# Output projection of a hybrid decoder layer: the residual addition moved from VectorE into GpSimd's accumulating transfers

**Trace summary.** One profiled execution on the slowest core, in us unless ns is written; L12 is line 12 of the kernel. 1 busy time (PEld: TensorE's weight loads), 2 busy tenths in 40 slices (PEclk: granted clock), 3 DMA queues, 4 the chain that ended last, 5 costly groups with the idle time before them and its releaser, 6 DMA issues. The chain is left out here.

```text
span 4017.9 us, 53394 instructions; the slowest of 8 cores (3990.2 to 4017.9 us)
## 1 busy us (share of the span) xinstructions
PE 3688.9 (92%) x18479; PEld 1755.3 (44%) x18479; DVE 1858.6 (46%) x2578; ACT 1419.1 (35%) x2240; POOL 201.7 (5%) x132
## 2 busy tenths in 40 slices
PE   4999999999999999999599979967787999999997
PEld 1444444444444444444244456734233444444443
DVE  2344444445444444452656356745565333333332
ACT  1333333333333333332134456734442222223331
POOL 1000000000000000000100001054000000000001
PEclk8999999999999999999799989977888999999998
DMA  9521221211222222116356589777499521222211
GB/s 154 82 53 32 53 52 44 53 47 38 53 53 74 73 65 74 50 35 134 114 170 207 164 203 223 200 177 183 147 271 197 114 63 43 63 63 63 63 19 45
DMA packets 283793, 402.94 MB, mean 100 GB/s; under 512 B 54856, under 2 KB 181704, under 8 KB 279432
## 3 DMA queue, kind: packets, MB, share of 16 engines
q1 hardware_dynamic: 222144, 307.44, 25.9%
q0 software_dynamic: 61392, 92.10, 14.1%
HBM read 303.37 MB, written 137.63 MB: 110 GB/s over the span
## 5 line engine op out<-in xcount | busy, mean ns | idle before, releaser
L298 PE MATMUL f1pG<-f1hT,f1win 128*128 128x512 bf16 x2816 | 668.6, 380 | 32.7 <-DMA f1win<-ffn_w_in 31.9
L305 PE MATMUL f1pU<-f1hT,f1win 128*128 128x512 bf16 x2816 | 667.1, 380 | 0.0
L322 PE MATMUL f1pY<-f1act,f1wout 128*128 128x512 bf16 x2816 | 616.1, 380 | 6.2 <-ACT f1aq L333 5.1
L477 DVE TENSOR_TENSOR f1act<-f1sg,f1pU 128x512 bf16<-128x512 bf16 x352 | 241.5, 686 | 697.3 <-PE f1pU L305 542.2
L380 ACT ACTIVATE f1sg<-f1pG 128x512 bf16<-128x512 f32 x352 | 209.7, 596 | 670.4 <-PE f1pG L298 666.8
L298 PEld LDWEIGHTS f1pG<-f1hT,f1win 128*128 128x128 bf16 x2816 | 275.8, 98 | 368.4 <-issue 39.6
L322 PEld LDWEIGHTS f1pY<-f1act,f1wout 128*128 128x128 bf16 x2816 | 276.2, 98 | 341.0 <-issue 11.2
L305 PEld LDWEIGHTS f1pU<-f1hT,f1win 128*128 128x128 bf16 x2816 | 276.2, 98 | 334.3 <-issue 3.7
L477 DVE TENSOR_TENSOR f2act<-f2sg,f2pU 128x512 bf16<-128x512 bf16 x176 | 120.8, 686 | 452.3 <-PE f2pU L305 392.8
L322 PE MATMUL f2pY<-f2act,f2wout 128*128 128x512 bf16 x1408 | 306.3, 379 | 0.0
L305 PE MATMUL f2pU<-f2hT,f2win 128*128 128x512 bf16 x1232 | 291.0, 379 | 0.0
(11 more groups left out here) (211 smaller groups left out, 3894.7 us busy)
## 6 DMA issues: line engine op xcount, KB each, us to landing
f1xa<-xT SPq DMA_DIRECT2D x16, 2048.0 KB, 9.8
f1ysb<-xT POOLq DMA_DIRECT2D x15, 2048.0 KB, 16.2
qk<-ipsta SPq DMA_DIRECT2D x160, 128.0 KB, 2.0
h2T<-f1h2c SPq DMA_DIRECT2D x128, 128.0 KB, 1.7
iph<-h2T SPq DMA_DIRECT2D x16, 1024.0 KB, 6.7
opx<-x1T SPq DMA_DIRECT2D x8, 2048.0 KB, 14.5
x2T<-opysb SPq DMA_DIRECT2D x16, 1024.0 KB, 7.8
x1T<-f1ysb SPq DMA_DIRECT2D x7, 2048.0 KB, 6.6
```

Source lines behind the costliest of these rows:

```text
L298: ins = e.matmul(pG[m % 2][:], lhsT=win[:, c, f * 128:(f + 1) * 128], rhs=hrow(i, c), start=(c == 0), stop=(c == 7))
L305: ins = e.matmul(pU[m % 2][:], lhsT=win[:, c, DFF + f * 128:DFF + (f + 1) * 128], rhs=hrow(i, c), start=(c == 0), stop=(c == 7))
L322: ins = e.matmul(pY[m % 2][:], lhsT=wout[:, f, j * 128:(j + 1) * 128], rhs=act(f), start=(f == 0), stop=(f == NF - 1))
L477: e.tensor_tensor(out=act(f), in0=sg[m % 2][:], in1=pU[m % 2][:], op=ALU.mult).then_inc(dve_m, 1)
```

**Starting point.**

- busy time over the span: TensorE 3688.9 us (92%), VectorE 1858.6 us, ScalarE 1419.1 us, GpSimd 201.7 us
- matmuls of the output projection (L1611): first 2880.6 us, last 3033.9 us after the start
- GpSimd asks for the second FFN's weights (L118): from 3037.3 us
- first matmul of the second FFN: 3063.4 us
- transfers' share of 16 engines, 2860 to 2881 us: 0.54
- 2935 to 2979 us, 2979 to 3038 us (output projection): 0.91, 0.85
- 3064 to 3122 us (first tile of the second FFN): 1.09

**Reference program.**

```python
def rms_norm(x, g):
    xf = x.astype(jnp.float32)
    y = xf * lax.rsqrt(jnp.mean(xf * xf, axis=-1, keepdims=True) + NORM_EPS)
    return (y * g.astype(jnp.float32)).astype(x.dtype)

def reference(x, ...):          # x: (4, 8192, 1024) float32
    x = x + 0.5 * rms_norm(swiglu(rms_norm(x, ffn1_pre_g), ffn1_w_in, ffn1_w_out), ffn1_post_g)
    ...                         # attention and state-space halves of the mixer
    mixed = jnp.concatenate([attn, ssm], axis=-1) @ w_mix_out
    x = x + rms_norm(mixed, mix_post_g)                      # the output projection
    x = x + 0.5 * rms_norm(swiglu(rms_norm(x, ffn2_pre_g), ffn2_w_in, ffn2_w_out), ffn2_post_g)
    return x
```

**Patch.** The results of `norm` are sent to x1T by GpSimd's transfers with addition, so x1T itself becomes the sum. The x tiles are no longer loaded, VectorE no longer adds, x2T is gone, and the second FFN reads x1T. SyncE's queue has only the loads of catT and the early load of the first tile for the second FFN. On GpSimd's queue the stores of tiles 0 to 5 come ahead of the first two weight blocks, tile 6 after them, and tile 7 between the third and the fourth block. `opfree` keeps the addresses of the other buffers as they were.

```diff
-                xb = [S("opx%d" % i, [128, 8, T], F32) for i in range(2)]
+                S("opfree", [128, 16, T], F32)
...
-                def add(e, ti, c):
-                    y = ysb[ti % NYS][:, c, :]
-                    if c == 0:
-                        e.wait_ge(s_x[ti % 2], 16 * nload(ti))
-                    e.wait_ge(dve_m, 8 * ti + c + 1)
-                    e.tensor_tensor(out=y, in0=y, in1=xb[ti % 2][:, c, :], op=ALU.add).then_inc(dve_a, 1)
+                def store(e, ti):
+
+                    sl = ti % NYS
+                    for h in range(2):
+                        e.wait_ge(dve_m, 8 * ti + 4 * h + 4)
+                        e.dma_start(out=dview(x1T, 4 * h, 4, ti * T, T), in_=ysb[sl][:, 4 * h:4 * h + 4, :], accum_op=ALU.add).then_inc(s_st[sl], 16)
 
                 @block.gpsimd
                 def _(e):
+                    for ti in range(NT_OWN - 2):
+                        store(e, ti)
 
                     e.wait_ge(s_c[1], 16 * nload(NT_OWN - 1))
-                    e.wait_ge(s_x[1], 16 * nload(NT_OWN - 1))
                     for b in range(NB // 2):
                         load_win(e, F2, w2_in, b)
+                    store(e, NT_OWN - 2)
 
                 @block.sync
                 def _(e):
-                    def load_x(ti):
-                        if ti >= 2:
-                            e.wait_ge(dve_a, 8 * (ti - 1))
-                        e.dma_start(out=xb[ti % 2][:], in_=dview(x1T, 0, 8, ti * T, T)).then_inc(s_x[ti % 2], 16)
-
                     def load_c(ti):
                         if ti >= 2:
                             e.wait_ge(pe_y, 8 * (ti - 1))
                         e.dma_start(out=cin[ti % 2][:], in_=dview(catT, 0, 8, ti * T, T)).then_inc(s_c[ti % 2], 16)
-                    def store(ti):
-                        sl = ti % NYS
-                        for h in range(2):
-                            e.wait_ge(dve_a, 8 * ti + 4 * h + 4)
-                            e.dma_start(out=dview(x2T, 4 * h, 4, ti * T, T), in_=ysb[sl][:, 4 * h:4 * h + 4, :]).then_inc(s_st[sl], 16)
                     load_c(1)
-                    load_x(0)
-                    load_x(1)
                     for ti in range(2, NT_OWN):
                         load_c(ti)
                         if ti == 5:
 
                             e.wait_ge(s_st[0], 16 * nst(0, 3))
-                            e.dma_start(out=xe[:, :, 0:T], in_=dview(x2T, 0, 8, 0, T)).then_inc(F2["s_x"], 16)
-                        store(ti - 2)
-                        load_x(ti)
-                    store(NT_OWN - 2)
-                    store(NT_OWN - 1)
+                            e.dma_start(out=xe[:, :, 0:T], in_=dview(x1T, 0, 8, 0, T)).then_inc(F2["s_x"], 16)
...
                     e.wait_ge(F2["dve_n"], 8)
-                    for b in range(NB // 2, NB):
-                        load_win(e, F2, w2_in, b)
+                    load_win(e, F2, w2_in, 2)
+                    store(e, NT_OWN - 1)
+                    load_win(e, F2, w2_in, 3)
                     e.wait_ge(pe_y, 8 * NT_OWN)
                     e.wait_ge(pe_s, 8 * NT_OWN)
-                    e.wait_ge(dve_a, 8 * NT_OWN)
                     stored(e)
```

More of the change, by code:

```diff
@@ L69, in build @@
     rdT = internal("rdT", [8, HALF], F32)
-    x2T = internal("x2T", [D, HALF], F32)
     h2T = internal("h2T", [D, SEQ], BF16)
@@ L1519, in outproj_phase @@
                 s_c = [P["s_c"], sem("op_c1")]
-                s_x = [sem("op_x%d" % b) for b in range(2)]
                 s_st = [sem("op_st%d" % b) for b in range(NYS)]
@@ L1523, in outproj_phase @@
                 act_y, act_r = sem("op_act_y"), sem("op_act_r")
-                dve_r, dve_m, dve_a, dve_r0 = sem("op_dve_r"), sem("op_dve_m"), sem("op_dve_a"), sem("op_dve_r0")
+                dve_r, dve_m, dve_r0 = sem("op_dve_r"), sem("op_dve_m"), sem("op_dve_r0")
                 def nload(ti):
@@ L1656, in _ @@
                             norm(e, ti, c)
-                            if c >= 1:
-                                add(e, ti, c - 1)
-                        add(e, ti, 7)
                         if ti == NT_OWN - 3:
@@ L1676, in last_tile @@
                         norm(e, NT_OWN - 1, f - 1)
-                    if 2 <= f <= 9:
-                        add(e, NT_OWN - 1, f - 2)
                 def stats(e):
@@ L1761, in build @@
             before = outproj_phase(P, F2, block)
-            ffn_phase("f2", 2, F2, x2T, tiles2, w2_out, G_F2PRE, G_F2POST, outT, None, None, before["weights"], nothing, nothing, block, before)
+            ffn_phase("f2", 2, F2, x1T, tiles2, w2_out, G_F2PRE, G_F2POST, outT, None, None, before["weights"], nothing, nothing, block, before)
     return nc
```

**Effect.** Change in run time: +0.32%.

The changed kernel is slower by about a third of a per cent: the ratio of its time to that of the kernel before is 1.0032, with a 95% interval of 1.0016 to 1.0048, some 13 us. The plain medians of the 17 runs of each kernel, 4032.4 and 4034.61 us, also hold executions that were slowed from outside; the ratio leaves those out. The forecast was 28 us less. The profiled execution's span is 4025.6 us on its slowest core, core 5, against 4017.9 us on core 7.

What follows compares the result with a forecast made beforehand. The prediction took transfers, not arithmetic, to bound the kernel around the change. Of a 66 us ceiling it counted 15 us from catT waits and 13 us from weight waits, 28 us less: 3988 us, between 3968 and 4010 in 8 of 10 cases.

Steps and rivals of the forecast that it cites:

- That transfers bound this stretch, and not arithmetic: Around the change: TensorE waits 28.0 us for catT in the output projection, 37.9 us for the second FFN's first weights.
- The price of the accumulating transfer: Output projection: 2 MB accumulating takes 16.2 us, 1 MB plain 7.8; one a tile, beside catT, about fills 15.6 us.
- 15 of the 28 us: Output projection: catT loads go out a tile ahead, off the blocking stores, saving 15 of TensorE's 28.0 us wait.
- 13 of the 37.9 us: Second FFN's first tile: weights start about 25 us earlier but share the queue with late stores; 13 us saved.
- the rival: Second FFN's first tile, follow-up theory: fourth weight block asked for too late, behind the last tile's store; no chance given.
- The way to the slower side that the prediction named: Eight cores' DRAM adds double 16.2 us: eight tiles some 260 us, not 157; perhaps 30 back; about 4085 us; slower 0.13.

**Why the prediction was wrong.**

The forecast was 28 us less; the changed kernel took some 13 us more. The main cause is the accumulating store itself. With the stores left in the same queue and order but sent without the addition (the residual is then missing from the sum), the output projection, the gap behind it and the first tile of the second FFN took 238.9 us together (mean of the cores) instead of 279.7: the accumulation costs 41 us. All the rest of the change, without the x loads, the additions and the stores on SyncE's queue and with the weights asked for earlier, was worth 34 us (272.8 to 238.9). Making the stores accumulate gave that back and 7 us more.

- **That transfers bound this stretch, and not arithmetic, was right.** Between the first request for the second FFN's weights and the arrival of the fourth block, the transfer engines are full before and after (shares of 1.07 and 1.10), while the stretch grew from 94 to 120 us on the slowest core.
- **The price of the accumulating transfer was about right, and was held against the wrong thing.** The prediction took 16.2 us for an accumulating 2 MB "where nothing presses", beside 7.8 us for 1 MB stored plainly, which makes the addition look nearly free. But the 7.8 us is a store under load; where little pressed, a plain store of 2 MB landed after 6.6 us in the same profile. By the queues' shares an accumulating tile takes 13.2 us of all 16 engines, a plain one 6.2 us (16.78 MB in 50 us). Set beside catT (1.05 MB, about 3 us), as the prediction did, the 13.2 us do about fill TensorE's 15.6 us a tile. Held against what it replaced, a load and a plain store of the same tile, it removes nothing: 106 us of engine time came, 99 us went. The trace of before had this price: from 300 to 700 us GpSimd's queue moved nothing but four such transfers and took 12.3% of the 16 engines, 5.9 us a megabyte, where SyncE's queue took 3.1.
- **The step "15 of the 28 us" that TensorE waits for catT failed.** The projection went from 153.9 to 151.3 us, no more than two executions that send the same transfers there differ by (151.3 and 154.0 us). The queue was free, as foreseen: its loads waited for nothing but the buffers that TensorE's multiplications free. But a load of catT took 19.3 us (median on the slowest core) to land beside the accumulating stores, where it had taken 15.0; beside plain stores it takes 7.7 us, and the projection 127.5 us. The prediction gave no reason why 15 us should be left where the engines are about full by its own count. The Trainium skill says ("DMA: Bandwidth & Descriptors", "Issuing engines are not separate DMA queues") that transfers issued by different engines run on the same 16 DMA engines and interleave. The trace agrees: with the same loads in SyncE's queue, 19.3 against 7.7 us hang on what GpSimd's stores do.
- **The step "13 of the 37.9 us" that TensorE waits for weights failed.** The weights were indeed asked for earlier: before the change 3.4 us after the projection's last matmul began, with it 14.7 us ahead (slowest cores), 18 us instead of the foreseen 25. The gap shrank by 12.5 us. But the first FFN tile grew by 22 us, so gap and tile together went from 118.9 to 128.4 us: the earlier start gained nothing where the engines were full and the load around the weights had grown. Before, two tiles were left to be stored there, plainly; after, three, at twice the price (by the prices above 40 us of engine time instead of 12). With those three tiles alone sent plainly the stretches took 263.2 us instead of 279.7.
- **The x loads that were saved had partly run where there was room.** While the first tiles were multiplied, the transfer engines' share was 0.51 before (2880 to 2914 us) and 0.18 after (2874 to 2908 us). The load of x had used that time; the accumulating store can't begin before the norm, so all of its work comes late. The engines stood idle once more from 2999 to 3019 us (0.19), behind a load of catT that had taken 38.91 us: TensorE had stood still, so no next store was ready. What this uneven load costs by itself was not measured.
- **The order of GpSimd's queue, the rival, is not the cause.** With the fourth weight block asked for ahead of the last store the three stretches took 279.9 us, since TensorE then waited for w_out. With that block held back in the kernel before until the last norm, they took 275.1 us against 272.8. The order was not changed together with plain stores, where it might still count.
- **The way to the slower side that the prediction named did not come.** It was that adding into DRAM from eight cores costs twice the 16.2 us a tile. A tile took 13.2 us of the engines; the loss is smaller and lies elsewhere. (That way's own terms, 4016 + 103 - 30 us, give 4089 us and not 4085.)

Open remains what keeps the first FFN tile at 100 us with plain stores. The transfer engines are full there too (1.09 from 2996 to 3111 us), but neither fewer bytes nor another order was tried.

**What to carry to other kernels.**

Here an accumulating transfer into DRAM saved a load and an addition on VectorE, but no time of the transfer engines: it cost them as much as the load and the plain store together (106 against 99 us). Compare a new kind of transfer with the old one at the same load. Where transfers set the pace, add up the engine time of all transfers in the stretch, at the price of each kind, before asking what an earlier request is worth. Look also at when each transfer may begin: a load that can run ahead in a quiet stretch was replaced by work that can only come late.

**What the runs showed of the hardware.**

- For the same 108.88 MB, GpSimd's queue counts 69840 packets with accumulating stores and 65744 with plain ones, 256 more for each of the 16 stores, and takes 16.7% of the engines' span instead of 15.5%, 56 us more. Not all of that need be the stores' own: SyncE's queue, with the same 273.88 MB, took 942 us beside them and 923 us (23.2% x 3976.7) beside plain ones. The Trainium skill ("Collectives: The Full Stack", "Stop ④ — SDMA + CCE: where bytes move and the add happens") says of a reduce-scatter between ranks that it becomes "read-read-write with the add free in between". That this kernel's accumulating store goes the same way is not shown. It takes 6.3 us a megabyte of the engines against 3.0 us; whether the add or the second read takes it, no run here tells apart.
- The page's count of bytes read from HBM is 286.59 MB with accumulating and with plain stores alike: the old value that the sum needs does not appear in it. Here the count of bytes hides what the share of the engines shows.
- GpSimd is busy for about 1.29 us with the issue of one accumulating megabyte and 0.75 us with a plain one. Its loads of weights took 0.918 us each (median) before, 1.454 us in the changed kernel, and 0.919 us again with the stores plain. Little of it was on the path: of the chain of the changed kernel's slowest core, 1.65 us just ahead of the first weights are such issues (1.63 us with plain stores).
